# Routed experts in strips of 32 columns, four experts to a pass

**Trace summary.** One profiled execution on the slowest core, in us unless ns is written; L12 is line 12 of the kernel. 1 busy time (PEld: TensorE's weight loads), 2 busy tenths in 40 slices (PEclk: granted clock), 3 DMA queues, 4 the chain that ended last, 5 costly groups with the idle time before them and its releaser, 6 DMA issues. The chain is left out here.

```text
span 2111.7 us, 24666 instructions
## 1 busy us (share of the span) xinstructions
PE 1754.2 (83%) x8708; PEld 932.3 (44%) x8708; DVE 597.1 (28%) x1717; ACT 430.7 (20%) x911; POOL 292.4 (14%) x508
## 2 busy tenths in 40 slices
PE   5799998699986788865669966999999999999960
PEld 2354444355443555542335543444444444444420
DVE  0222222556663133332225552111111111111116
ACT  1121111455553122211114320000000000000002
POOL 0011010000000676600000000111111111111110
PEclk9799999799999699986789977999999999999985
DMA  9699994522321899929942205888888888888847
GB/s 334 216 293 309 293 312 130 122 53 85 103 67 45 319 358 346 345 100 411 415 145 90 84 30 225 304 324 315 312 315 328 316 303 324 317 323 307 322 163 242
DMA packets 123405, 514.29 MB, mean 244 GB/s; under 512 B 23192, under 2 KB 63800, under 8 KB 104824
## 3 DMA queue, kind: packets, MB, share of 16 engines
q1 hardware_dynamic: 94552, 331.68, 44.6%
q0 software_dynamic: 26400, 176.97, 23.2%
q10 hardware_dynamic: 2384, 4.72, 0.6%
HBM read 464.20 MB, written 116.23 MB: 275 GB/s over the span
## 5 line engine op out<-in xcount | busy, mean ns | idle before, releaser
L400 PE MATMUL a_bank<-a_w_in,a_x_t 128*128 128x512 f32 (+1 forms) x576 | 233.1, 566 | 6.6 <-DVE a_x_t L332 5.9
L1875 PE MATMUL ex_down_bank<-ex_w_down,ex_hidden_t 128*128 128x512 f32 x512 | 227.4, 597 | 12.3 <-issue 11.9
L1852 PE MATMUL ex_gate_bank<-ex_w_gate,ex_x_t 128*128 128x512 f32 x512 | 228.1, 599 | 0.7 <-issue 0.7
L1857 PE MATMUL ex_up_bank<-ex_w_up,ex_x_t 128*128 128x512 f32 x512 | 224.9, 592 | 0.0
L825 POOL DMA_INDIRECT lat_turned_pages<-cache_blocks,lat_block_index x128 | 121.3, 947 | 423.1 <-DVE lat_row_index L987 384.4
L400 PEld LDWEIGHTS a_bank<-a_w_in,a_x_t 128*128 128x128 f32 x576 | 110.2, 193 | 124.3 <-issue 101.5
L1852 PEld LDWEIGHTS ex_gate_bank<-ex_w_gate,ex_x_t 128*128 128x128 f32 x512 | 98.3, 192 | 125.0 <-issue 123.9
L1857 PEld LDWEIGHTS ex_up_bank<-ex_w_up,ex_x_t 128*128 128x128 f32 x512 | 97.3, 190 | 122.5 <-issue 122.5
L1875 PEld LDWEIGHTS ex_down_bank<-ex_w_down,ex_hidden_t 128*128 128x128 f32 x512 | 94.7, 190 | 124.6 <-issue 124.6
L1916 DVE TENSOR_TENSOR ex_hidden<-ex_gated,ex_up_bank 128x512 f32<-128x512 f32 x32 | 22.0, 689 | 419.4 <-PE ex_up_bank L1857 419.4
L1490 PE MATMUL mix_bank<-mix_w_out,mix_o_t 128*128 128x512 f32 x288 | 127.5, 601 | 1.8 <-DVE mix_o_t L1642 1.0
(11 more groups left out here) (302 smaller groups left out, 1963.0 us busy)
## 6 DMA issues: line engine op xcount, KB each, us to landing
ex_w_gate<-w_gate SPq DMA_DIRECT2D x32, 2048.0 KB, 7.9
ex_w_up<-w_up SPq DMA_DIRECT2D x32, 2048.0 KB, 7.9
ex_w_down<-w_down SPq DMA_DIRECT2D x32, 2048.0 KB
sw_v_new<-state_sw_v POOLq DMA_DIRECT2D x32, 1020.0 KB, 14.9
sw_k_new<-state_sw_k POOLq DMA_DIRECT2D x32, 1020.0 KB, 17.5
win_k_t<-window_k_t SPq DMA_DIRECT2D x8, 2560.0 KB, 15.1
win_v<-window_v SPq DMA_DIRECT2D x8, 2560.0 KB
com_y<-expert_rows SPq DMA_DIRECT2D x16, 512.0 KB
```

The lines of the kernel that those rows point to most:

```text
L400: last = mm(proj[n][:, 0:width], x_t[:, k, :], w_in[:, k, c0:c0 + width], start=(k == 0), stop=(k == KC - 1))
L1852: last = mm(gate_bank[:, :], x_t[:, k, :], w_gate[:, k, :], start=(k == 0), stop=(k == KC - 1))
L1857: last = mm(up_bank[:, :], x_t[:, k, :], w_up[:, k, :], start=(k == 0), stop=(k == KC - 1))
L1875: last = mm(down_bank[:, cols], hidden_t[:, k, :], w_down[:, k, cols], start=(k == 0), stop=(k == FC - 1))
```

**Timings so far.**

| | before |
|---|---|
| timed runs, median (lowest to highest) | 2118.93 us (2109.06 to 2121.78) |
| profiled execution, its own time | 2113.55 us |
| its span in the profile | 2111.7 us |
| PE busy | 1754.2 us, 83% |
| DVE, ACT, POOL busy | 597.1, 430.7, 292.4 us |
| gate, up and down matmuls of the experts | 228.1, 224.9, 227.4 us, 512 instructions each |
| moved by DMA | 514.29 MB, mean 244 GB/s |

**Reference program.**

```python
h = rmsnorm(x, norm_ffn)                              # 1088 tokens x 1024
g_idx = argmax(softmax(h @ w_rg + b_rg))              # 1 of 4 groups
top_p, top_i = top_k(softmax(e_logits[g_idx]), 2)     # 2 of its 8 experts
gates = g_gate * top_p / sum(top_p)
# for every expert e, on the tokens that chose it (D_EXPERT = 512):
y = (silu(h_e @ w_gate[e]) * (h_e @ w_up[e])) @ w_down[e]
x = x + segment_sum(y * gates, token)                 # two rows for each token
out = rmsnorm(x, norm_final)
```

**Change tried.** The experts are ordered by how many tokens chose them. The one with the most is handled in late blocks of 128 rows, as before the change; the other 31 go in eight groups of four (the last of three). A pass takes 32 tokens of each expert of a group: each expert's 32 columns of the stationary operand are a column strip of the array, with that expert's matrix as moving data, into its own 32 partitions of PSUM. Six groups get three passes, the last two get two; rows beyond that room go to late blocks. There are two weight buffers of four experts' matrices (8 MB each), and gate, up and down take turns in them; a buffer is given back when all passes have read it. x is stored to HBM and read again in `combine`, since its room in SBUF is taken. The plan uses small lookups by matmul. The core of the diff:

```diff
-MAX_BLOCKS = -(-N_TOKENS * TOP_K // P) + EXPERTS
-SLOT_BLOCKS = MAX_BLOCKS + 2
+STRIPS, STRIP_ROWS = 4, 32
+PASSES = (3, 3, 3, 3, 3, 3, 2, 2)
+EXPERTS_IN = (4, 4, 4, 4, 4, 4, 4, 3)
+STRIP_BLOCKS = sum(PASSES)
+LATE_BLOCKS = 32
+SLOT_BLOCKS = STRIP_BLOCKS + LATE_BLOCKS
+WEIGHT_COLS = KC * D_EXPERT
...
-class ExpertWeights:
+class ExpertStrips:
 
 
     def __init__(self, nc, ctx):
-        def sb(name, shape):
-            return ctx.enter_context(nc.sbuf_tensor(f"ex_{name}", shape, F32))
-
-        self.w_gate, self.w_up, self.w_down = sb("w_gate", [P, KC, D_EXPERT]), sb("w_up", [P, KC, D_EXPERT]), sb("w_down", [P, FC, D_MODEL])
-
-        self.tickets = ctx.enter_context(nc.sbuf_tensor("ex_tickets", [P, SLOT_BLOCKS, 2], I32))
-
-        self.x_kept = ctx.enter_context(nc.sbuf_tensor("x_kept", [P, TILES, D_MODEL], F32))
-        self.gate_in, self.up_in, self.down_in = (nc.alloc_semaphore(f"ex_{n}_in") for n in ("gate", "up", "down"))
...
+        self.matrix = [sb("matrix0", [P, STRIPS, WEIGHT_COLS])]
+        self.token, self.goal = sb("token", [P, SLOT_BLOCKS], I32), sb("goal", [P, SLOT_BLOCKS], I32)
+        self.order = sb("order", [1, EXPERTS], I32)
+        self.weights_in = [nc.alloc_semaphore(f"ex_weights_in{b}") for b in range(2)]
...
+    def load(self, sp, t, m, experts):
+
+        name = ("w_gate", "w_up", "w_down")[m % 3]
+        rows = FC if m % 3 == 2 else KC
+        for j, e in enumerate(experts):
+            to = self.matrix[m % 2][:, j, :].rearrange("p (k n) -> p k n", k=rows)
+            sp.dma_start(to[:, :, :], t[name][bass.ds(e, 1), :, :].rearrange("e (p k) n -> p (e k) n", k=rows)).then_inc(self.weights_in[m % 2], 16)
...
+                    sp.dma_start(t["x_mid"][at, :], x_mid[:, :]).then_inc(x_stored, 16)
...
-                load_expert(sp, t["expert"], t, 0)
+                sp.wait_ge(order_kept, 1)
+                first_group = t["expert"].experts_of(sp, 0)
+                t["expert"].load(sp, t, 0, first_group)
...
+                for g in range(5):
+                    n = min(4, CHOICES - 4 * g)
+                    last = mm(looked[:, 16 * g:16 * g + 4 * n], hot_t[0:n * EXPERTS, g, :], tables[0:n * EXPERTS, 0:n, :].rearrange("p c v -> p (c v)"), start=True, stop=True)
+                last.then_inc(looked_up, 1)
...
-            @block.gpsimd
-            def _(gp):
-                @stepped(gp, TILES)
-                def _(i):
-                    gp.wait_ge(x_added, i + 1)
-
-                    nc.gpsimd.tensor_tensor(pool_carrier[:, :], ident[:, 0:1], ident[:, 0:1], ALU.add)
-                    nc.gpsimd.tensor_copy(t["expert"].x_kept[:, bass.ds(i, 1), :].rearrange("p a n -> p (a n)"), x_mid[:, :]).then_inc(x_kept, 1)
-
-                gp.wait_ge(x_kept, TILES)
...
+        w.matrix.append(sb("matrix1", [P, STRIPS, WEIGHT_COLS]))
+        m = t["mix"]
+        x, y = [m.w_out[:, p, :] for p in range(3)], [m.w_out[:, 3 + p, :] for p in range(3)]
+        gated = [m.w_out[:, 6, 0:D_EXPERT], m.w_out[:, 6, D_EXPERT:D_MODEL], m.w_out[:, 7, 0:D_EXPERT]]
+        hidden = [m.w_out[:, 7, D_EXPERT:D_MODEL], m.g_out[:, 0:D_EXPERT], m.g_out[:, D_EXPERT:D_MODEL]]
+        x_t, hidden_t = [sb(f"x_t{p}", [P, KC, P]) for p in range(3)], [sb(f"hidden_t{p}", [P, FC, P]) for p in range(3)]
...
+                for g in range(GROUPS_OF_STRIPS):
+                    of_group = w.experts_of(sp, g)
+                    for m in range(max(3 * g, 1), 3 * g + 3):
+                        if m >= 2:
+                            sp.wait_ge((gate_done, up_done, down_done)[(m - 2) % 3], nth((m - 2) // 3, PASSES[(m - 2) // 3]))
+                        w.load(sp, t, m, of_group)
...
+                with sp.Fori(0, count) as b:
+                    e = sp.value_load(t["block_expert"][0:1, bass.ds(b, 1)], min_val=0, max_val=EXPERTS - 1)
+                    wait_apart(sp, t, hidden_done, b + STRIPPED)
+                    sp.dma_start(whole(0, KC), t["w_gate"][bass.ds(e, 1), :, :].rearrange("e (p k) n -> p (e k) n", k=KC)).then_inc(late_gate_in, 16)
...
-                def step(b):
-                    pe.wait_ge(x_t_lo, b + 1)
-                    pe.wait_ge(x_t_hi, b + 1)
-                    pe.wait_ge(gate_in, 16 * b + 16)
...
+                def weights_loaded(m):
+                    loads = sum(EXPERTS_IN[n // 3] for n in range(m % 2, m + 1, 2))
+                    pe.wait_ge(w.weights_in[m % 2], 16 * loads)
+
+                def rise(m, g, p, banks, done):
+
                     for k in range(KC):
-                        last = mm(gate_bank[:, :], x_t[:, k, :], w_gate[:, k, :], start=(k == 0), stop=(k == KC - 1))
+                        if p == 0 and k == 0:
+                            weights_loaded(m)
+                        for j in range(EXPERTS_IN[g]):
+                            last = mm(banks[p][strip(j), :], x_t[p][:, k, strip(j)], chunk(m, j, k, 0), start=(k == 0), stop=(k == KC - 1))
+                    last.then_inc(done, 1)
...
+                for g in range(GROUPS_OF_STRIPS):
+                    for p in range(PASSES[g]):
+                        gate(g, p)
+                    up(g, 0)
+                    up(g, 1)
+                    turn_hidden(g, 0)
+                    if PASSES[g] == 3:
+                        up(g, 2)
+                        turn_hidden(g, 1)
+                        down(g, 0)
+                        turn_hidden(g, 2)
+                        next_x(g, 0)
+                        down(g, 1)
...
-        x = t["expert"].x_kept
+        x = [sb(f"x{u}", [P, D_MODEL]) for u in range(2)]
...
+                    sp.dma_start(x[u][0:n, :], t["x_mid"][bass.ds(i * P, n), :]).then_inc(y_in[u], 16)
```

More of the change, by code:

```diff
@@ new lines, in mix_and_route @@
+        key_row, key_col, above, place = sb("key_row", [P, EXPERTS]), sb("key_col", [P, 1]), sb("above", [P, EXPERTS]), sb("place", [P, 1])
+        order_hot, group_steps, in_group = sb("order_hot", [EXPERTS, EXPERTS]), sb("group_steps", [P, 7]), sb("in_group", [P, 1])
+        few, fewest, first, within = sb("few", [P, 1]), sb("fewest", [P, 1]), sb("first", [P, 1]), sb("within", [P, 1])
+        room, extra, extra_steps, late_of, late_end = sb("room", [P, 1]), sb("extra", [P, 1]), sb("extra_steps", [P, TILES]), sb("late_of", [P, 1]), sb("late_end", [P, 1])
@@ L1693, in _ @@
[L1693 to L1703, removed]
@@ new lines, in _ @@
+                plan(v_.tensor_scalar(above[:, :], key_row[:, :], key_col[:, 0:1], None, ALU.is_gt))
+                plan(v_.tensor_reduce(place[:, :], above[:, :], AX.X, ALU.add))
+                v_.tensor_scalar(order_hot[:, :], iota[0:EXPERTS, 0:EXPERTS], place[0:EXPERTS, 0:1], None, ALU.is_equal).then_inc(order_marked, 1)
+                v_.tensor_scalar(first[:, :], place[:, :], 1.0, None, ALU.is_lt)
+                plan(v_.tensor_scalar(group_steps[:, :], fours[:, :], place[:, 0:1], None, ALU.is_le))
@@ new lines, in _ @@
+                plan(v_.tensor_reduce(in_group[:, :], group_steps[:, :], AX.X, ALU.add))
+                v_.tensor_scalar(few[:, :], in_group[:, :], 6.0, None, ALU.is_ge)
+                v_.tensor_scalar(fewest[:, :], in_group[:, :], 7.0, None, ALU.is_ge)
+                plan(v_.scalar_tensor_tensor(within[:, :], in_group[:, :], -4.0, place[:, :], ALU.mult, ALU.add))
+                v_.tensor_scalar(table[:, 1:2], within[:, :], float(STRIP_ROWS), -float(STRIP_ROWS), ALU.mult, ALU.add)
+                v_.scalar_tensor_tensor(table[:, 0:1], in_group[:, :], 3.0, fewest[:, :], ALU.mult, ALU.subtract)
@@ new lines, in _ @@
+                plan(v_.tensor_scalar(room[:, :], few[:, :], -32.0, 96.0, ALU.mult, ALU.add))
+                plan(v_.scalar_tensor_tensor(table[:, 2:3], first[:, :], -96.0, room[:, :], ALU.mult, ALU.add))
+                plan(v_.tensor_tensor(extra[:, :], count_col, table[:, 2:3], ALU.subtract))
+                plan(v_.tensor_scalar(extra_steps[:, :], hundreds[:, :], extra[:, 0:1], None, ALU.is_lt))
+                dve.wait_ge(ordered, 1)
+                v_.tensor_copy(t["expert"].order[:, :], side[0:1, 0:EXPERTS]).then_inc(order_kept, 1)
@@ L1750, in sem, with sems, psums @@
             return phase_semaphore(nc, t["phase_sems"], f"ex_{name}")
+        def sems(name, n):
+            return [sem(f"{name}{u}") for u in range(n)]
+        def psums(name, n):
+            return [ctx.enter_context(nc.psum_tensor(f"ex_{name}{u}", [P, 512], F32)) for u in range(n)]
         w = t["expert"]
-        w_gate, w_up, w_down, gate_in, up_in, down_in = w.w_gate, w.w_up, w.w_down, w.gate_in, w.up_in, w.down_in
-        tickets = w.tickets
-        token, goal = sb("token", [P, 1], I32), sb("goal", [P, 1], I32)
@@ new lines, in nth, with use, side, passes_of @@
+        def nth(g, p):
+            return sum(PASSES[0:g]) + p
+        def use(p, g):
+            return sum(1 for n in range(g) if p < PASSES[n])
+        def side(u, g, p):
+            return sum((n + 1 - u) // 2 for n in PASSES[0:g]) + p // 2
```

(168 more changed lines are left out.)

329 lines of the change are left out of this document (188 added, 141 removed).

**Predicted.** TensorE bounds the expert stage before, the loads after. Its 745.7 us become 640 (585 of transfers, some 20 ahead; plus 14, 40, 20), 107 less; planning and last stage cost 8 each: net 91 less, 2028 us, range 1965 to 2085.

**Outcome.** The kernel now needs 5.7% less time.

The change takes the kernel from 2116.99 us (median of 4 runs) to 1993.51 us (4 runs, 1989.04 to 1996.47): ratio 0.9426, 95% interval 0.9401 to 0.9451. The profiled execution took 1992.32 us, its span is 1990.5 us.

A forecast was written before the change was run, and what follows sets the result against it.

The forecast's parts named there:

- fourfold overlap of the strips: Expert stage matmuls: four strips share the array, about 0.11 us per instruction against 0.44 for a whole-array one.
- the bound before: Expert stage before the change: TensorE bounds it, busy 339.14 of 350 us, with the DMA share at 0.86.
- the bound after: Expert stage with the change: the loads bound, 201 MB of weights and about 24 MB of rows, 585 us.
- 536: Expert stage: TensorE time for 22 passes and one late block, 23 times about 23.3 us, 210 less.
- stalls where buffers of 8 MB turn over: Expert stage: stalls at the turnover of the weight buffers, 20 us added to the transfers.
- the 20 us of transfers ahead of the first matmul: Start of the expert stage: of 585 us of transfers some 20 lie ahead of the first matmul.
- 565 us of transfers: Expert stage: transfers of weights and rows, 585 us at 385 GB/s, without some 20 ahead of the first matmul.
- 14 us of last passes: End of the expert groups: the last passes add 14 us to the transfers.
- 40 for the late block: End of the expert stage: the late block runs in series and adds 40 us.
- longer planning: Planning of the experts' work: takes about 8 us longer, set against the gain.
- The last stage: Last stage: 8 us longer, as 4.5 MB of x are read on top of what moves at 229 GB/s.
- The rival: Expert passes: waits for weights drop the clock to 1.2 GHz, about 2350 us; slower by over 1% had chance 0.07.

**Why the prediction was right, and where its terms were off.**

The prediction said 2028 us, faster by 91, with TensorE as the bound before, a fourfold overlap of the strips, and the loads as the bound after. Measured were 1993.5 us, 123.5 us less, inside the range of 1965 to 2085 and on the quick side of it. The overlap and the bound before came as said; the bound after was half right, and one term of the stage was mis-sized.

**The main cause, as predicted.** TensorE bounded the expert stage before: 722.5 us busy in 746 (time, then busy time of PE, PEld, DVE, ACT and POOL, the granted clock, the DMA share and GB/s):

```profile
1295.00:2041.00 746.00, 722.50 (x1920) 341.56 (x1920) 84.87 (x128) 58.11 (x97) 96.40 (x255) 1.00 0.83 306
```

Four strips of 32 columns at four column positions of the array run at the same time, so that 22 passes and one late block do the work of 32 blocks. In the stage's strips and late block TensorE is busy 538 us, 184 less; the prediction had 536. With the four strips of each pass put at one position from the second group on, and the same loads and instructions, the kernel took 3073.2 us instead of 1993.5; the three gate passes of a group took 82.59 us instead of 20.81, a factor of 3.97. The fourfold overlap had been read from the window attention of the kernel before, whose 16 instructions of 512 columns took 3.62 us at a granted clock of 0.52, near the lower level of 1.2 GHz. Halving that time for the full clock gave the right price, 0.11 us for an instruction (measured: 0.108).

The Trainium skill, in "TensorE: Matmul & The Clock Gate", section "Part 3: Packing small matmuls — row/col tiling", lets matmuls at distinct column groups run concurrently and gives 2.38 times for three such tiles of 512 columns. This trace agrees that they overlap, and shows 3.97 times for four, in long rows of accumulating float32 matmuls; for this kernel the measurement decides.

**The bound after: both engines, nearly balanced.** The prediction said that TensorE no longer bounds and the loads do. That was only half true. With a quarter of the weights moved from the second group on the kernel took 1940.8 us and a group of three passes 68.7 us, so TensorE alone needs 68.7 of the 76.7 us. In the second group the loads add 8.0 us: a wait of about 6 us for the up matrices, and about 2 us more in the two passes behind it, in which the granted clock was 0.88. From the first gate matmul to the end the loads cost 58.5 us, 37.6 of them in five groups of three passes and 25.1 in the two groups of two, where 13.9 us of gate passes stand beside a whole load. The balance is close over the whole stage: from the first gate to the last down matmul of the strips TensorE took 505.1 us with a quarter of the weights, and the 206 MB that moved in the change's strips are 510 us at the 404 GB/s of its full stretches, by estimate. The change took 567.8.

So the predicted stalls where buffers of 8 MB turn over were real, though the waits for the up matrices alone, 43.6 us, are twice the 20 us that stood for them. They come for the most part from how the loads are cut, waited for and given back. In the change the DMA engines stood at a share of 0.07 for 7 us of a group and at 0.99 for the other 69.5 (1429.5 to 1499.0 us). With each matrix loaded and waited for in two halves the kernel took 1946.9 us, and with the halves given back one by one too 1937.5 us, at a share of 1.01 all through a group. How much of that the smaller transfers alone would give was not run; about 5 us came ahead of the first gate matmul, where no half is waited for. Without the gathered rows from the third group on the kernel took 1980.3 us, 13 less, of which 4.6 us lay ahead of the first gate matmul, where the two programs are the same.

**The term that was mis-sized: the 20 us of transfers ahead of the first matmul.** The sum put 565 us of transfers (585 less 20) behind the first matmul, 14 us of last passes, 20 of stalls, and 40 for the late block. Measured are 567.8 us for the strips, where 599 were forecast, and 40.3 for the late block. The total was right: 225 MB of weights and rows were forecast, and 16.5, 206.1 and 3.2 MB, together 226, moved from the first load to the first gate matmul, in the strips and in the late block. What lay ahead was twice the term: the first load goes out at 1266.6 us, 40.7 us before the first gate matmul, and in this time the DMA engines are full (columns as above):

```profile
1266.60:1307.30 40.70, 13.12 (x69) 11.64 (x69) 10.96 (x27) 1.19 (x2) 4.69 (x5) 0.58 0.99 405
```

Before the change the first load already went out 25.3 us ahead of the first gate matmul (1269.8 and 1295.1 us); the 12.2 us by which that matmul now comes later and an issue 3.2 us earlier make the rest. These 20.7 us more are two thirds of the 31 us. The 3.2 MB of the late block, about 8 us, had been counted both in the transfers and in its own 40 us. By this reckoning the two make 29 of the 31 us; no run was made for it.

The other terms of the strips came out right only together. While the DMA engines were full they moved about 404 GB/s and not 385, so the 206 MB are about 510 us and not 535. What stands beside them is then about 58 us and not 34. That these two cancel was luck.

**The two prices.** The prediction charged 8 us for longer planning. It came out shorter: the first gather goes out 40.1 us behind the last store of h instead of 45.7. The first gate matmul started 12.2 us later all the same, 10.2 of it behind that store, since TensorE turns the rows of all three passes first, and these became ready about 6 us apart beside the first up load of 8 MB. With the same loads in transfers of 1 MB they became ready 3.7 us apart. The last stage took 4.3 us longer, not 8: from the last matmul to the end 75.2 us instead of 70.9, at 286 GB/s instead of 229, so most of the added reading of x (4.5 MB) went into room that was there.

**The rival did not come.** It was that waits for weights would hold the clock at 1.2 GHz for all passes and the kernel would take about 2350 us. Within the groups behind the first the granted clock fell only around the waits, to 0.74 inside one and 0.88 behind it, and was 0.95 over the whole of the strips; TensorE was busy 512 of 567.8 us.

**What to carry to other kernels.**

Where blocks of rows are much emptier than the array is wide (here 68 rows of 128 on average), put four of them side by side in 32-column strips: four different moving operands cost hardly more than one, if each has its own column position. Then work out the time of the loads again for each group and not for the stage, since the two engines may now be balanced, and let a load be waited for and given back in parts: here the same bytes in halves were worth another 56 us. Where a group has few passes, give it smaller loads or more passes to hide them under: two groups of two passes cost 25 of the 58 us (this remedy was not run). Measured overlap elsewhere in the same kernel is a good price, once its clock is taken into account.

**What the runs showed of the hardware beyond what was expected.**

- Four column strips with four different moving operands lost almost nothing: 0.108 us for each instruction against 0.430 at one position, beside DMA engines that moved 398 GB/s.
- TensorE and the DMA engines were at their limits together for whole groups: busy 60.83 of 61.70 us at full clock with 412 GB/s moved. The Trainium skill, in "DMA: Bandwidth & Descriptors", section "Where 436 GB/s comes from", gives about 358 GB/s as what binds transfers between HBM and SBUF; its measured row of 425 GB/s for 16 MB on a single core, in the section "Measured (HBM→SBUF, 128 partitions, SWDGE, issued from GpSimd)", is the nearer one to this single-core trace, which measured 412 over 61.7 us.
- Behind each of the seven waits for up matrices, 4.1 to 12.2 us long, the passes ran slower: two up passes took 15.3 to 16.9 us with the change and 13.9 us where there was no wait. The granted clock was 0.88 in the 15.7 us behind a wait of 6 us.
